# Ranking pieces kept out of certain slots of an expert stream, and a second chunk ranked before the first dot

### Which function is being tuned?

```python
def peer_ffn(x, w_q, subkeys, u_tab, v_tab):
    ...
        q = (xb @ w_q).reshape(n, PEER_HEADS, 2, PEER_HALF).astype(jnp.float32)
        s = jnp.einsum('nhpc,pkc->nhpk', q, sk)
        sv, si = lax.top_k(s, PEER_TOPK)
        cand = sv[:, :, 0, :, None] + sv[:, :, 1, None, :]
        cand_id = si[:, :, 0, :, None] * PEER_KEYS + si[:, :, 1, None, :]
        fv, fi = lax.top_k(cand.reshape(n, PEER_HEADS, PEER_TOPK * PEER_TOPK), PEER_TOPK)
        eid = jnp.take_along_axis(cand_id.reshape(n, PEER_HEADS, PEER_TOPK * PEER_TOPK), fi, axis=-1)
        gw = jax.nn.softmax(fv, axis=-1)
        u = u_tab[eid]
        act = jax.nn.gelu(jnp.einsum('nhkd,nd->nhk', u, xb).astype(jnp.float32), approximate=False)
        coef = (gw * act).astype(x.dtype)
        return jnp.einsum('nhk,nhkd->nd', coef, v_tab[eid])
```

### What does the change do?

Slots 5 to 10 and 47 to 56 after the first slot of tiles 1 and 2, slots 5 to 10 after the start of tile 3, and slots 8 to 14 of tile 0 are named crowded. In a crowded slot the planner places no piece, if the pieces left until the chunk is routed, and one more, still fit into the slots left. Chunk 1 goes on up to `routed` (16 pieces for one head) ahead of the first dot, where it stopped at 12. No operation is added or removed.

```diff
--- before.py
+++ after.py
@@ -1733,6 +1733,12 @@
+        crowded = set()
+        for t in range(NT):
+            for lo, hi in ((5, 11), (47, 57)):
+                crowded.update(range(base_of(t) + lo, base_of(t) + hi))
+        crowded.update(range(3 * TILE + 5, 3 * TILE + 11))
+        crowded.update(range(8, 15))
         plan_chunk(0)
         plan_chunk(1)
         for n in range(-1, slots):
@@ -1740,6 +1746,8 @@
             if n >= 0 and c < C:
                 left, slack = pieces(c)["routed"] - at_piece, start_of[c] - ROWS - 4 - n
                 room = 1 if left <= slack else 2 if left <= 2 * slack else 3
+                if n in crowded and left + 1 <= slack:
+                    room = 0
             count = 0
             while count < room and c < C:
                 marks = pieces(c)
@@ -1747,7 +1755,7 @@
                     break
                 if at_piece == marks["exped"] and c and n < exp_at[c] + 2:
                     break
-                if n < 0 and c == 1 and at_piece == 12:
+                if n < 0 and c == 1 and at_piece == marks["routed"]:
                     break
                 at_piece += 1
                 count += 1
```

### What does the profiler show before the change?

The page is one execution under the profiler, slowest core; times in us unless marked ns, Lnnn a source line. Parts: engine busy times, 40 slices in busy tenths (PEclk is TensorE's granted clock), DMA queues, the critical chain, the costliest instruction groups (busy, mean ns, idle before and its releaser), DMA issues. The chain is left out here.

```text
span 2502.0 us, 27950 instructions
## 1 busy us (share of the span) xinstructions
PE 2011.0 (80%) x10229; PEld 1049.1 (42%) x10229; DVE 1375.0 (55%) x3393; ACT 715.0 (29%) x2051; POOL 604.8 (24%) x529
## 2 busy tenths in 40 slices
PE   8998777556868866868866565669998999999998
PEld 5665344111532521432521111126875544886543
DVE  4556865768885468777468875442425422013433
ACT  1132422333363223363233333220023310014230
POOL 0002443444433334434334444410000000000000
PEclk9998899787978887988977778889999999999999
DMA  7636999999999999999999999966723143440431
GB/s 245 227 126 231 397 410 412 420 421 421 418 417 392 419 419 416 419 417 382 417 414 421 421 421 420 415 263 210 279 92 132 41 168 111 172 152 19 158 117 52
DMA packets 187333, 744.44 MB, mean 298 GB/s; under 512 B 26343, under 2 KB 45823, under 8 KB 121657
## 3 DMA queue, kind: packets, MB, share of 16 engines
q0 software_dynamic: 73728, 536.90, 52.0%
q1 hardware_dynamic: 100484, 201.82, 22.6%
q10 hardware_dynamic: 12984, 3.94, 0.8%
HBM read 741.49 MB, written 1.12 MB: 297 GB/s over the span
## 5 line engine op out<-in xcount | busy, mean ns | idle before, releaser
L2133 PE MATMUL psum<-expert_rows,coefs_on_diagonal 64*64 64x512 f32 x4096 | 673.5, 767 | 418.3 <-ACT coefs_on_diagonal L2551 415.2
L2234 DVE SCALAR_TENSOR_TENSOR expert_rows<-expert_rows,x 128x1024 f32<-128x1024 f32 x512 | 627.4, 1226 | 422.2 <-DMA expert_rows<-in_peer_uv,expert_ids 415.2
L2722 POOL DMA_INDIRECT expert_rows<-in_peer_uv,expert_ids x512 | 600.2, 1172 | 1034.5 <-PE psum L2133 771.9
L2133 PEld LDWEIGHTS psum<-expert_rows,coefs_on_diagonal 64*64 64x64 f32 x4096 | 146.3, 158 | 799.7 <-ACT coefs_on_diagonal L2551 601.1
L321 PE MATMUL psum<-xT,ring 128*128 128x256 f32 (+2 forms) x1472 | 323.2, 381 | 1.8 <-DMA ring<-in_mlstm_w_in 1.8
L2541 ACT ACTIVATE gelu_dots<-dots 128x2 f32<-128x2 f32 x256 | 52.1, 203 | 889.2 <-DVE expert_rows L2234 881.3
L321 PEld LDWEIGHTS psum<-xT,ring 128*128 128x128 f32 (+2 forms) x1472 | 268.9, 183 | 58.8 <-issue 13.1
L2551 ACT ACTIVATE coefs_on_diagonal<-ident,coefs 128x128 f32<-128x128 f32 x512 | 177.5, 394 | 8.3
L1806 PEld LDWEIGHTS psum<-xT,ring 128*128 128x128 f32 (+1 forms) x1088 | 131.5, 185 | 77.5 <-issue 77.5
L1806 PE MATMUL psum<-xT,ring 128*128 128x128 f32 (+1 forms) x1088 | 151.1, 291 | 0.0
L2544 ACT ACTIVATE coefs<-gelu_dots,gate_weights 128x1 f32<-128x1 f32 x512 | 123.0, 287 | 8.4
(11 more groups left out here) (429 smaller groups left out, 2008.0 us busy)
## 6 DMA issues: line engine op xcount, KB each, us to landing
ring<-in_w_in SPq DMA_DIRECT2D x64, 1024.0 KB
ring<-in_peer_w_q SPq DMA_DIRECT2D x24, 1024.0 KB
first_modulation_weights<-in_w_ada SPq DMA_DIRECT2D x12, 1024.0 KB, 7.3
ring<-in_mlstm_w_in SPq DMA_DIRECT2D x16, 768.0 KB
ring<-in_w_out SPq DMA_DIRECT2D x12, 1024.0 KB
ring<-in_w_ada SPq DMA_DIRECT2D x12, 1024.0 KB
expert_rows<-in_peer_uv,expert_ids POOLq DMA_INDIRECT x512
ring<-in_rglru_w_in SPq DMA_DIRECT2D x8, 1024.0 KB
```

Source lines behind the costliest of these rows:

```text
L2133: last = pe.matmul(psum[64 * half:64 * half + 64, 2 * t + m, :], diag[tokens, n % DIAGS, tokens], rows[tokens, at_, D + half * 512:D + (ha ...
L2234: dve.scalar_tensor_tensor(out=rows[:, at_, 0:D], in0=rows[:, at_, 0:D], scalar=1.0, in1=x[:, n // TILE % NT, :], op0=ALU.mult, op1=ALU.mu ...
L2722: pool_.indirect_dma_start(out=rows[:, n % ROWS, :], out_offset=None, in_=table, in_offset=bass.IndirectOffsetOnAxis(ap=ids[:, at_:at_ + 1 ...
```

### How fast was the old version?

| what | value |
|---|---|
| time, median of 3 runs | 2502.94 us (2501.53 to 2508.19) |
| the profiled execution, its own time | 2503.82 us |
| its span in the trace | 2502.0 us |
| first gather starts | 226.4 us |
| last gather starts | 1640.1 us |
| VectorE busy, 55% of the span | 1375.0 us |
| GpSimd idle ahead of gathers, until TensorE had added a row | 771.9 us |
| VectorE idle ahead of dots in the stream, until rows had landed | 407.7 us |
| gathered by the queue of the indirect transfers | 536.90 MB |

### What happened to the run time?

New time over old: 0.9978, so close to no change.

The changed kernel took 2498.66 us (median of 20 runs, 2492.93 to 2504.53), the kernel before 2505.64 us beside it (20 runs). The ratio is 0.9978, with a 95% interval from 0.9971 to 0.9985: about 5.5 us less (2505.64 x 0.0022), between 3.8 and 7.3; the two medians lie 7.0 us apart. The profiled execution has a span of 2494.0 us, against 2502.0 us. VectorE's idle time ahead of dots until rows had landed is 404.6 us in this trace; in that of the kernel before it is 415.2 us over all dots, and not the 407.7 us of the table ahead.

A forecast was written before the change was run, and what follows sets the result against it. The prediction took gathered-row transfers to bound the stream. From 2502.9 us it subtracted 4.5 us for the second tile's hole and 2 us net for the early one, giving about 2496.5 us, range 2491 to 2503.

The forecast's parts named there:

- The stream is bound by the transfers of the gathered rows: Whole stream: where nothing else holds it, the DMA engines are fully busy at 421 GB/s; VectorE's idle time matters less.
- The second tile's hole: Beside and just behind the second tile's recurrence, 1125 to 1150 us: 5.4 us of transfers lost, about 4.5 us expected back.
- The pieces dealt to the slots behind the recurrence: Second tile, up to the next norm: nine buffers should carry about 9 us of moved VectorE work; slower case reopens everything.
- The early hole: At 285 to 290 us transfers fall to 190 GB/s, 2.7 us lost; starting chunk 2 three slots earlier gains 2 net.
- The first dot: Start of the stream: it comes 1.7 us later by four pieces, mostly hidden while the first nine rows land.
- the rule for slots 8 to 14: Early slots of tile 0: it does nothing, since too little slack is left there.
- Nothing at the first tile's recurrence: First tile's recurrence: no idle transfers seen, so no gain expected; the slower case opens some 3 us there.
- The norms: Norms other than the one behind the second tile's recurrence: no idle transfers seen, so no gain expected.

### Why was the prediction right, and which of its steps were wrong?

The change saved its time in two places: at the first slots of the stream, where one more chunk was ranked ahead of the first dot (2.5 us), and beside the recurrence of the first tile, where ten slots were kept free of ranking (2.0 us). Behind the recurrence of the second tile it gained about 0.6 us. The sum, 5.1 us, agrees with the measured 5.5 us (3.8 to 7.3), and with the 6.4 us forecast; but two of the three steps behind the forecast missed, in opposite directions.

- **The stream is bound by the transfers of the gathered rows: right, but not by their bytes.** A row can be used when the last of its sixteen parts has landed. Around slot 300 those parts land some 10 us apart, so some transfers run ahead, and a hole in the total rate can lie in those alone. The dots start 0.1 us behind the sixteenth part in the median. The Trainium skill, "DMA: Bandwidth & Descriptors", section "Why a DMA increments its semaphore by 16 and not by 1", says of such transfers that each of the 16 engines posts a +1 to the semaphore, and that only the full 16 means that the data has landed. The trace agrees: sixteen landings a row, and dots that start 0.1 us behind the sixteenth.
- **The second tile's hole, of which 4.5 us of 5.4 should come back: wrong.** The transfers lost 5.4 us of bytes from 1125 to 1150 us, and the prediction counted nearly all of that as time. With the ten slots beside that recurrence (303 to 312) kept free and nothing else changed, the rate rose from 330 to 414 GB/s, and the 128 slots around took 368.9 us for 369.4. The mean of the four kernels with these slots kept free is 369.0 us, of the four without 369.6. What shows the cause: between slots 322 and 344 the first and last parts of a row land 3.3 us apart in the kernel before, and 9.2 us apart in the changed one. In the hole the leading transfers had stood still while the last ones caught up (9.3 us apart at slot 314, 3.1 at slot 328); with the hole filled they kept their lead, and with these ten slots alone kept free the last parts came only 0.4 us sooner where the first came 5.5 us sooner. The bytes won are a lead that no dot used. The pieces dealt to the slots behind the recurrence were not the reason: with that ranking left out almost wholly the stretch still took 369.0 us.
- **The early hole, 2 us net from ranking a second chunk ahead of the first dot: right.** From the first gather to slot 128 the mean is 358.4 us with the chunk ranked ahead (four kernels) and 360.9 without (four), 2.5 us less; the part alone gave 358.4. Here the hole reached the last part. Between slots 16 and 31 of the kernel before the parts of a row landed only 2.4 us apart, and the last parts of rows 22 and 24 came 7.5 us apart, where two rows take 5.0; with the chunk ranked ahead and nothing else changed they came 5.0 us apart, in the changed kernel 5.6. The first dot came 1.7 us later as forecast, and by slot 16 that was made up. That the rule for slots 8 to 14 does nothing is read from the planner: none of these slots has the slack that it asks for.
- **Nothing at the first tile's recurrence: wrong.** With its ten slots (175 to 184) alone kept free, the stretch from slot 128 to 256 took 378.0 us for 380.0. I had read the busy share of the DMA engines (1.06 at 750 us) as "no hole", while the rate there was 303 GB/s: a load of small packets of 384 bytes took part of the share, and fewer rows came. With that load left out, the kernel before and the changed one lie only 0.8 us apart there, so the gain probably lies mostly in how the load and the rows share the engines. That is not shown: it rests on one trace of each kernel.
- **The norms (slots 5 to 10 of the last three tiles): nothing, as far as the runs show.** From slot 384 on, where the third of them lies, the changed kernel took 320.4 us and the kernel before 320.3. The first two were not tried alone; with the first tile's recurrence alone kept free, and not its norm, the stretch took 378.0 us, with both 377.7.

That the forecast of the time, 2496.5 us, was near is in part luck: the 4 us too many at the second tile and the 2 us too few at the first partly cancelled. It also started from 2502.9 us, and the kernel before took 2505.6 in the comparison.

### What carries over to other kernels?

When transfers bind, compare kernels at equal steps of the consumer (here the start of dot n), not by GB/s in a window: a filled hole counts only if the last part of each transfer comes sooner. The busy share of the DMA engines should be read together with the rate: here it was 1.06 while small packets ran and the rate fell to 303 GB/s. Moving work off a crowded place paid 2.5 us at the start of this stream, where the parts of a row landed some 2 us apart, and 0.6 us where some transfers were already 10 us ahead.

### What did the runs show of the hardware?

- The sixteen parts of one gathered row (1 MB) landed 2.4 us apart early in the stream (means of slots 16 to 31 of the kernel before) and 10.6 us apart at slots 290 to 311. The spread grew most from slot 128 on, where 22 MB of other loads ran beside the rows of 128 slots (from 3.6 us at slots 96 to 127 to 9.1 at 224 to 255), but stayed near 3 us at slots 32 to 63 with 8.5 MB of them. It shrank in the hole (to 3.3 us), and grew again where hardly anything else was transferred, from 5.0 us at slots 345 to 383 to 7.3 from slot 420 on. What sets it was not tried. The Trainium skill, "Perfetto Trace Analysis", section 'What "DMA-bound" means', lists single DMA engines among the things that can bind; the trace agrees as far as the last part paces the dots, though it does not name the engine of a part.
- The second load of two gate matrices, 1 536 packets of 384 bytes, 0.6 MB in all, cost 5.1 us in the kernel before and 3.6 us in the changed one, by one trace with it and one without it each. At the 421 GB/s of the undisturbed stream its bytes would take 1.4 us, by estimate.
